# Units of seven products whose sums are added up in one PSUM region, with partial sums copied out by ScalarE

## The chip, the cores and the metric

One core of one Trainium2 chip runs the whole program: TensorE (PE) for the matmuls, VectorE (DVE), ScalarE (ACT), GpSimd (POOL) and SyncE (SP), which issues the loads. The metric is the device time of one execution in microseconds, lower is better; several runs are given by their median.

## What is computed

A trunk of two layers over 512 tokens of width 1024, all in float32. Each layer is a half-step SwiGLU FFN, a token mixer and a second half-step SwiGLU FFN; a final RMS norm follows. The change is inside the four FFNs:

```python
def swiglu(h, w_gate, w_up, w_down):
    return (jax.nn.silu(h @ w_gate) * (h @ w_up)) @ w_down

for i in range(DEPTH):
    x = x + 0.5 * swiglu(rms_norm(x, ffn1_norm[i]), ffn1_w_gate[i], ffn1_w_up[i], ffn1_w_down[i])
    ...
    x = x + 0.5 * swiglu(rms_norm(x, ffn2_norm[i]), ffn2_w_gate[i], ffn2_w_up[i], ffn2_w_down[i])
```

The hidden width is 2816, eleven blocks of 256 columns.

## The kernel before, in words

Every float32 operand is split into a high part (rounded to fp32r by a ScalarE copy) and a low part (a VectorE difference), and every product of two operands is three matmuls: high by high, high by low, low by high. Activations are kept transposed: channels on the partitions, the 512 tokens along the free axis.

An FFN is cut by hidden blocks into three parts of three, four and four (PART_PAIRS, L111). A hidden block needs two units, an even one for the gate (result in the tile gs) and an odd one for up (tile us). In the first part a unit is plain: 48 matmuls of 512 columns (L556 to L576). In the other two a unit is done by the Strassen-Winograd scheme: the weight block (1024 by 256) and the input (512 tokens by 1024) are cut into two by two blocks, and seven products of half size replace eight. Each product is four steps of 128 channels by three matmuls, 12 matmuls of 256 columns (L618); a unit of seven is 84 of them. A part of this kind is a row of eight units (n0 to n0+7) and then four w_down units (d = 0 to 3) of 48 matmuls that add the part's contribution to x. There are two such parts in each FFN and four FFNs, so 64 units of seven in all.

Even units write the PSUM tiles psum0 and side0, odd ones psum1 and side1, two banks each. The weight sums T1 to T4 (VectorE, t_sums, L1601), high parts (ScalarE: hi_b1 for B11 and B21, hi_t123 for T1, T2, T3, hi_rest for T4 and B22; L1070 to L1085) and low parts (VectorE: lo_first and lo_rest, L1614 and L1623) of a unit are made one or two units ahead. Each engine works its instructions in the written order and waits on semaphores: product_done and unit_done are raised by TensorE, part_made and split_made by VectorE when weight parts stand. SP loads the 1 MB weight block of unit n+2 when unit n-1 is done (the table free7 at L404), since three raw buffers go round.

In the last unit of a row there is no next unit to prepare. There split_d(k, 0) stands in place of it: ScalarE (L1093) and VectorE (L1631) split the first w_down block, 128 by 2048 elements.

The combination of the products before: the seven products lie in seven PSUM regions. ScalarE copies P1 out (L1128), VectorE adds P1 to two of the others (L1658), then U2 to two more (L1663), makes the corner (L1664), and after the unit the remaining half (L1670); after an odd unit it multiplies gate and up (L1674). ScalarE takes the Silu of the gate unit in one instruction of 1024 columns (L1041) during the up unit, and makes the high part of the product (L1091), VectorE its low part (L1576).

Of the kernel before, what the change touches and what calls it, by code (L numbers as in the profile page):

```python
# [25 lines left out]
P = 128  # L26
# [49 lines left out]
def trunk(nc, x, ffn1_norm, ffn1_w_gate, ffn1_w_up, ffn1_w_down, mix_norm, w_in, b_gate, b_ln_g,  # L76
# [46 lines left out]
    with ExitStack() as ctx:  # L123
# [40 lines left out]
        hi7_1 = [at(f"hi7_1{a}", (80 - 16 * a) * KB_, 7 * Q, F32R) for a in range(2)]  # L164
        u2, p1_copy = wide[:, 0:HALF], wide[:, HALF:2 * HALF]
        u34 = acc

# [128 lines left out]
        t_made = sem("t_made")  # L296
        p1_copied = sem("p1_copied")
        part_made = sem("part_made")
# [235 lines left out]
        def _(pe):  # L534
# [82 lines left out]

            def product(o, col, x, w_h, w_l):  # L618

                for k in range(KH):  # L620
                    b = slice((x * KH + k) * HALF, (x * KH + k + 1) * HALF)
                    for n, (l, r) in enumerate(((w_h, s_hi), (w_h, s_lo), (w_l, s_hi))):
                        mm = nc.tensor.matmul(o[:, col:col + HALF], l(k), r[:, b], start=k == 0 and n == 0,  # L623
                                              stop=k == KH - 1 and n == 2)
                return mm

            def unit7(n, s0):

                s = n % 2
                o, o2 = begin(s), begin_side(s)  # L630
                _, w_lo_, _, t, hi = buffers7(n, s0)
                m = counts["unit7"].now()
                counts["unit7"].next()

                def w(at_col):
                    return lambda k: hi[:, at_col + k * P:at_col + (k + 1) * P]

                def t_lo(at_col):
                    return lambda k: t[:, at_col + k * P:at_col + (k + 1) * P]

                def b_lo(h, c):
                    return lambda k: w_lo_[:, ((h * KH + k) * 2 + c) * P:((h * KH + k) * 2 + c + 1) * P]

                pe.wait_ge(part_made, 3 * m + 1)
                product(o2, 2 * HALF, A11_, w(B11_), b_lo(0, 0)).then_inc(product_done, 1)
                product(o, HALF, A12_, w(B21_), b_lo(1, 0)).then_inc(product_done, 1)
                pe.wait_ge(part_made, 3 * m + 2)
                product(o, 0, S2_, w(T2_), t_lo(T2_)).then_inc(product_done, 1)
                product(o, 2 * HALF, S3_, w(T3_), t_lo(T3_)).then_inc(product_done, 1)
                product(o, 3 * HALF, S1_, w(T1_), t_lo(T1_)).then_inc(product_done, 1)  # L650
                pe.wait_ge(part_made, 3 * m + 3)
                product(o2, 0, A22_, w(T4_), t_lo(T4_)).then_inc(product_done, 1)
                unit()
                product(o2, HALF, S4_, w(B22_), b_lo(1, 1)).then_inc(unit_done, 1)

# [301 lines left out]
        def _(act):  # L957
# [72 lines left out]
            def ffn(layer, gain, last):  # L1030
# [50 lines left out]
                def hi_rest(n):  # L1081
# [3 lines left out]
                    hi(tile7(w, B22_), blocks(w_raw)[:, 1, :, 1, :])  # L1085

                def up_hi(i):
                    counts["ev1"].next()
                    counts["se1"].next()
                    act.wait_ge(act_made, counts["act"].next())  # L1090
                    nc.scalar.activation(pair(act_hi, i), us[:, :], ACT.Copy).then_inc(act_hi_made, 1)  # L1091
# [17 lines left out]
                for b, (p0, p1) in enumerate(PART_PAIRS):  # L1109
                    n0, k = PART_AT[b], 2 * (p1 - p0)  # L1110
                    if b > 0:
                        for n in range(n0, n0 + k):
                            m = counts["unit7"].now()
                            counts["unit7"].next()
                            if n == n0:

                                done(n - 1)
                                hi_b1(n + 1)
                                hi_t123(n + 1)
                            elif n % 2:  # L1120

                                counts["ev0"].next()
                                act.wait_ge(side_evacuated[0], counts["se0"].next())
                                silu()
                            else:
                                up_hi((n - n0) // 2 - 1)
                            act.wait_ge(product_done, 6 * m + 1)
                            nc.scalar.activation(p1_copy, side[n % 2][:, S:S + HALF], ACT.Copy).then_inc(p1_copied, 1)  # L1128
                            if n < n0 + k - 1:
                                if n > n0:  # L1130
                                    done(n - 1)
                                hi_rest(n + 1)
                            else:
                                split_d(k, 0)
                            if n < n0 + k - 2:
                                act.wait_ge(product_done, 6 * m + 2)
                                hi_b1(n + 2)
                                act.wait_ge(product_done, 6 * m + 5)
                                hi_t123(n + 2)
                            counts["unit"].next()  # L1140
                        up_hi(p1 - p0 - 1)
                    final = b == len(PART_PAIRS) - 1
# [77 lines left out]
            for layer in range(DEPTH):  # L1220
# [85 lines left out]
                counts["se0"].next(ATT)  # L1306
                counts["sd1"].next()

                def head_hi(n):
# [91 lines left out]
        def _(dve):  # L1401
            counts = {k: Count() for k in ("unit", "hi", "step", "h_hi", "sq", "acc", "side0", "side1", "std", "rstd",
                                           "silu", "act_hi", "gelu", "ln_std", "yc_hi", "yb_hi", "exp",
                                           "head", "gate", "merged", "pooled", "y", "half", "scored_b", "unit7",
                                           "l0", "l1", "l2", "s_hi", "t", "acc_hi")}
            counts |= {k: Count(1) for k in ("ev0", "ev1", "se0", "se1")}
# [123 lines left out]
            def ffn(layer, own, gain, last):  # L1530
# [43 lines left out]
                def act_lo_part(i):  # L1574
                    dve.wait_ge(act_hi_made, counts["act_hi"].next())
                    nc.vector.tensor_tensor(pair(act_lo, i), us[:, :], pair(act_hi, i).bitcast(F32),  # L1576
                                            ALU.subtract).then_inc(act_ready, 1)

                def inner(i):
# [16 lines left out]
                    dve.wait_ge(silu_made, counts["silu"].next())  # L1596
                    nc.vector.tensor_tensor(us[:, :], us[:, :], gs[:, :], ALU.mult).then_inc(act_made, 1)
                    act_lo_part(i)
                    behind_pair(i)

                def t_sums(n):  # L1601
                    w_raw, w_lo_, t, t_lo, w = buffers7(n, s0)
                    i = index7(n) % 3
# [5 lines left out]
                    i_.then_inc(t_made, 1)  # L1609
                    dve.wait_ge(t_made, counts["t"].next())  # L1610
                    nc.vector.tensor_tensor(tile7(t, T4_), b[:, 1, :, 0, :], tile7(t, T2_), ALU.subtract).then_inc(t_made, 1)
                    dve.wait_ge(t_made, counts["t"].next())
# [27 lines left out]

                def two_halves(t):
                    return t.rearrange("p (h t) -> p h t", h=2)

                def twice(t):
                    return t.unsqueeze(1).broadcast_to([P, 2, HALF])

                def unit7(b, n, n0, k, pending):
                    s = n % 2
                    m = counts["unit7"].now()
                    counts["unit7"].next()  # L1650
                    dst = us if s else gs
                    if n < n0 + k - 1:
                        lo_first(n + 1)
                    else:
                        split_d(k, 0)
                    dve.wait_ge(product_done, 6 * m + 3)
                    dve.wait_ge(p1_copied, m + 1)
                    chain(nc.vector.tensor_tensor(wide[:, :].rearrange("p (q t) -> p q t", t=HALF)[:, 0:3 + 4 * s:2 + 4 * s, :],  # L1658
                                                  two_halves(psum[s][:, 0:S]), twice(p1_copy), ALU.add))
                    if n < n0 + k - 1:  # L1660
                        lo_rest(n + 1)
                    dve.wait_ge(product_done, 6 * m + 5)
                    chain(nc.vector.tensor_tensor(two_halves(u34[:, :]), two_halves(psum[s][:, S:2 * S]), twice(u2), ALU.add))  # L1663
                    evac(s, nc.vector.tensor_tensor(dst[:, 3 * HALF:], psum[s][:, 3 * HALF:], u34[:, 0:HALF], ALU.add))  # L1664
                    if pending is not None:
                        act_lo_part(pending)
                    if n < n0 + k - 2:
                        t_sums(n + 2)
                    done()
                    v_ = side_out(s, nc.vector.tensor_tensor(dst[:, HALF:3 * HALF], side[s][:, 0:S], u34[:, :], ALU.add))  # L1670
                    if s == 1:
                        dve.wait_ge(side_evacuated[1], v_)
                        dve.wait_ge(silu_made, counts["silu"].next())
                        nc.vector.tensor_tensor(us[:, :], us[:, :], gs[:, :], ALU.mult).then_inc(act_made, 1)  # L1674

                for i in range(PART_PAIRS[0][1]):
                    inner(i)
                for b, (p0, p1) in enumerate(PART_PAIRS):
                    n0, k = PART_AT[b], 2 * (p1 - p0)
                    if b > 0:  # L1680
                        pending = None
                        for n in range(n0, n0 + k):
                            unit7(b, n, n0, k, pending)
                            pending = (n - n0) // 2 if n % 2 else None
                        act_lo_part(p1 - p0 - 1)
                    final = b == len(PART_PAIRS) - 1
# [384 lines left out]
```

## Time and profile before

| | |
|---|---|
| median of 3 runs | 2287.36 us (2287.18 to 2287.74) |
| profiled execution | span 2285.9 us from its first to its last instruction; its time stands for a run of 2287.36 us, with 1.46 us around the span |
| TensorE busy | 2275.0 us |
| VectorE busy | 1529.1 us |
| ScalarE busy | 849.6 us |
| mean granted TensorE clock | 0.999 |
| moved by DMA | 222.68 MB, mean 97 GB/s |

Matmuls are pipelined: a row's duration reaches from its start to its modelled end, and the next one starts earlier. How fast TensorE runs is read from the distance of starts. Times in timelines are microseconds from the start of the span.

### The profile page before, as it was taken

What the parts mean: (1) busy time and instruction counts of PE and PEld (TensorE: products, weight loads), DVE (VectorE), ACT (ScalarE), POOL (GpSimd) and SP (SyncE); (2) the same over time, 40 slices, a digit from 0 to 9 for tenths busy, and PEclk for the clock granted to TensorE, in tenths of its full rate; (3) what the DMA queues carried; (4) which work ended last, traced back from release to release, by engine and by line L of the source; (5) the groups of instructions that cost most, each with busy time, mean ns of one, the idle gap of its engine ahead of it and who ended that gap; (6) DMA issues with size and microseconds to landing.
All of it is one profiled execution on the core that took longest, in us unless ns stands there. A gap on an engine that the chain in (4) does not pass through costs nothing.

```text
span 2285.9 us, 31530 instructions
## 1 busy us (share of the span) xinstructions
PE 2275.0 (100%) x13549; PEld 1998.1 (87%) x13549; DVE 1529.1 (67%) x1721; ACT 849.6 (37%) x937; POOL 30.8 (1%) x70
## 2 busy tenths in 40 slices
PE   9999999999999999999999999999999999999998
PEld 7898998888888888989888989889888888899897
DVE  6895977455544568959668959665554355698694
ACT  5343433323522334424334434332244224344342
POOL 5000000000000000000000000000000000000000
PEclk9999999999999999999999999999999999999999
DMA  5324233322222423323223333332212333233232
GB/s 162 97 93 129 75 111 115 93 74 66 79 83 87 129 85 100 111 92 112 94 90 112 94 111 94 110 115 84 83 51 79 96 118 99 79 108 128 75 113 72
DMA packets 231393, 222.68 MB, mean 97 GB/s; under 512 B 4208, under 2 KB 229600, under 8 KB 231264
## 3 DMA queue, kind: packets, MB, share of 16 engines
q1 hardware_dynamic: 225744, 215.29, 30.0%
q10 hardware_dynamic: 5520, 5.51, 0.7%
q8 instruction: 100, 1.64, 0.3%
q14 instruction: 29, 0.24, 0.0%
HBM read 218.69 MB, written 2.10 MB: 97 GB/s over the span
## 4 chain that ended last, share of the span: by engine, by line
PE 99%; DVE 1%; ACT 0%; issue 0%; DVEq 0%; POOL 0%; POOLq 0%
PE psum L571 56%; PE psum L623 16%; PE side L623 12%; PE psum L837 6%; PE psum L771 2%; PE side L571 1%; PE psum L583 1%; PE side L894 1%; PE side L854 1%; PE side L874 0%; PE side L879 0%; PE side L781 0%; PE side L753 0%; PE side L862 0%; PE psum L698 0%; PE side L792 0%
## 5 line engine op out<-in xcount | busy, mean ns | idle before, releaser
L571 PE MATMUL psum<-h_hi,w_hi 128*128 128x512 f32 x944 | 369.5, 391 | 0.2 <-DVE wide L1446 0.2
L571 PE MATMUL psum<-h_hi,w_lo 128*128 128x512 f32 x944 | 367.4, 389 | 0.0
L571 PE MATMUL psum<-h_lo,w_hi 128*128 128x512 f32 x944 | 367.3, 389 | 0.0
L1424 DVE TENSOR_TENSOR w_lo<-raw,w_hi 128x2048 fp32r<-128x2048 f32 (+2 forms) x127 | 248.4, 1956 | 100.2 <-ACT w_hi L970 99.4
L970 ACT ACTIVATE w_hi<-raw 128x2048 fp32r<-128x2048 f32 (+2 forms) x127 | 208.6, 1642 | 246.9 <-PE psum L571 219.8
L623 PE MATMUL psum<-s_hi,hi 128*128 128x256 f32 x1024 | 289.8, 283 | 0.0
L623 PE MATMUL psum<-s_lo,hi 128*128 128x256 f32 x1024 | 289.8, 283 | 0.0
L571 PE MATMUL psum<-act_hi,w_lo 128*128 128x512 f32 x704 | 273.9, 389 | 0.0
L1068 ACT ACTIVATE hi<-t_sum 128x1536 fp32r<-128x1536 f32 (+1 forms) x128 | 134.2, 1055 | 264.7 <-DVE t_sum L1608 264.7
L571 PE MATMUL psum<-act_hi,w_hi 128*128 128x512 f32 x576 | 224.1, 389 | 0.0
L571 PE MATMUL psum<-act_lo,w_hi 128*128 128x512 f32 x576 | 224.1, 389 | 0.0
L623 PE MATMUL psum<-s_hi,t_lo 128*128 128x256 f32 x768 | 217.3, 283 | 0.0
L623 PE MATMUL side<-s_lo,hi 128*128 128x256 f32 x768 | 217.3, 283 | 0.0
L623 PE MATMUL side<-s_hi,hi 128*128 128x256 f32 x768 | 217.3, 283 | 0.0
L571 PEld LDWEIGHTS psum<-h_hi,w_hi 128*128 128x128 f32 x944 | 177.2, 188 | 37.8 <-issue 0.7
L571 PEld LDWEIGHTS psum<-h_lo,w_hi 128*128 128x128 f32 x944 | 177.2, 188 | 37.3 <-issue 0.7
L571 PEld LDWEIGHTS psum<-h_hi,w_lo 128*128 128x128 f32 x944 | 177.2, 188 | 36.8
L623 PEld LDWEIGHTS psum<-s_hi,hi 128*128 128x128 f32 x1024 | 196.6, 192 | 0.0
L623 PEld LDWEIGHTS psum<-s_lo,hi 128*128 128x128 f32 x1024 | 196.6, 192 | 0.0
L1489 DVE SCALAR_TENSOR_TENSOR xT<-psum,xT 128x1024 f32<-128x1024 f32 x53 | 64.9, 1224 | 139.6 <-PE psum L571 139.3
L571 PEld LDWEIGHTS psum<-act_hi,w_lo 128*128 128x128 f32 x704 | 132.1, 188 | 27.4
L623 PEld LDWEIGHTS side<-s_hi,hi 128*128 128x128 f32 x768 | 147.4, 192 | 0.3
(272 smaller groups left out, 4342.2 us busy)
## 6 DMA issues: line engine op xcount, KB each, us to landing
raw<-in_ffn_w_up_dram SPq DMA_DIRECT2D x44, 1024.0 KB, 5.4
raw<-in_ffn_w_gate_dram SPq DMA_DIRECT2D x43, 1024.0 KB, 5.4
raw<-in_w_in_dram SPq DMA_DIRECT2D x42, 1024.0 KB, 5.3
raw<-in_ffn_w_down_dram SPq DMA_DIRECT2D x32, 1024.0 KB, 5.2
raw<-in_ffn_w_down_dram SPq DMA_DIRECT2D x16, 768.0 KB, 4.5
raw<-in_w_in_dram SPq DMA_DIRECT2D x24, 512.0 KB, 4.2
raw<-in_w_out_dram SPq DMA_DIRECT2D x8, 1024.0 KB, 5.3
raw<-in_w_proj_b_dram SPq DMA_DIRECT2D x8, 512.0 KB, 3.5
```

Source lines behind the costliest of these rows:

```text
L571: mm = nc.tensor.matmul(dst[:, c * S:(c + 1) * S], l[:, a], r[:, b], start=first and k == ks[0] and n == 0, stop=last and k == ks[-1] and ...
L583: mm = nc.tensor.matmul(o, l[:, k * P:(k + 1) * P], r[:, k * S:(k + 1) * S], start=(k == 0 and n == 0), stop=(k == KD - 1 and n == 2))
L623: mm = nc.tensor.matmul(o[:, col:col + HALF], l(k), r[:, b], start=k == 0 and n == 0, stop=k == KH - 1 and n == 2)
L771: mm = nc.tensor.matmul(d, l[:, k * S + t * P:k * S + (t + 1) * P], r[:, b], start=(k == 0 and m == 0), stop=(k == KD - 1 and m == 2))
L837: mm = nc.tensor.matmul(psum[0][:, c * S:(c + 1) * S], l[:, k * UNIT_N + c * P:k * UNIT_N + (c + 1) * P], r[:, k * S:(k + 1) * S], start=( ...
L854: nc.tensor.matmul(outs[b][h * HQ:(h + 1) * HQ, col:col + k1 - k0], t[rows_of(b), q + h * HQ:q + (h + 1) * HQ], t[rows_of(b), k + k0:k + k ...
L894: mm = nc.tensor.matmul(side[1][rows_of(b), KEYS + q0:KEYS + q1], v[:, col:col + HEAD_DIM], pT[b][:, c0:c0 + q1 - q0], start=(m == 0), sto ...
L970: nc.scalar.activation(w_hi[s][:, 0:k * n], raw[s][:, 0:k * n], ACT.Copy).then_inc(hi_made, 1)
L1068: nc.scalar.activation(dst, src, ACT.Copy).then_inc(hi_made, 1)
L1424: nc.vector.tensor_tensor(w_lo[s][:, a], raw[s][:, a], w_hi[s][:, a].bitcast(F32), ALU.subtract).then_inc(split_made, 1)
L1489: i_ = nc.vector.scalar_tensor_tensor(x_, src, scale, x_, ALU.mult, ALU.add)
```

## The change

TensorE now adds products in place. P1 opens a region of psum (columns 0 to 255), S2 by T2 is added to it (U2), S3 by T3 (U3), and A22 by T4 last; S1 by T1 (P5) opens a region of side, and S4 by B22 is added to it; A12 by B21 has one to itself. Between, ScalarE copies P1, U2 and P5 to SBUF, and TensorE waits for each copy before it goes on adding to the region (product_copied), and for VectorE's corner before the last product (corner_made). ScalarE also takes the last region out (take_last) and does the Silu in three pieces. VectorE adds the corner and, after the sixth product, two blocks at once. Its first weight sums of unit n+2 now stand ahead of the corner, the last one behind it. The order of the seven products changes. Load order, w_down units and plain units stay.

```diff
-            def product(o, col, x, w_h, w_l):
+            def product(o, col, x, w_h, w_l, add=False):
...
-                        mm = nc.tensor.matmul(o[:, col:col + HALF], l(k), r[:, b], start=k == 0 and n == 0,
-                                              stop=k == KH - 1 and n == 2)
+                        mm = nc.tensor.matmul(o[:, col:col + HALF], l(k), r[:, b], start=not add and k == 0 and n == 0,
+                                              stop=k == KH - 1 and n == 2, skip_group_check=True)
...
                 pe.wait_ge(part_made, 3 * m + 1)
-                product(o2, 2 * HALF, A11_, w(B11_), b_lo(0, 0)).then_inc(product_done, 1)
-                product(o, HALF, A12_, w(B21_), b_lo(1, 0)).then_inc(product_done, 1)
+                product(o, 0, A11_, w(B11_), b_lo(0, 0)).then_inc(product_done, 1)
                 pe.wait_ge(part_made, 3 * m + 2)
-                product(o, 0, S2_, w(T2_), t_lo(T2_)).then_inc(product_done, 1)
-                product(o, 2 * HALF, S3_, w(T3_), t_lo(T3_)).then_inc(product_done, 1)
-                product(o, 3 * HALF, S1_, w(T1_), t_lo(T1_)).then_inc(product_done, 1)
+                product(o2, 2 * HALF, S1_, w(T1_), t_lo(T1_)).then_inc(product_done, 1)
+                pe.wait_ge(product_copied, 3 * m + 1)
+                product(o, 0, S2_, w(T2_), t_lo(T2_), add=True).then_inc(product_done, 1)
+                product(o2, 0, A12_, w(B21_), b_lo(1, 0)).then_inc(product_done, 1)
+                pe.wait_ge(product_copied, 3 * m + 2)
+                product(o, 0, S3_, w(T3_), t_lo(T3_), add=True).then_inc(product_done, 1)
+                unit()
+                pe.wait_ge(product_copied, 3 * m + 3)
+                product(o2, 2 * HALF, S4_, w(B22_), b_lo(1, 1), add=True).then_inc(product_done, 1)
                 pe.wait_ge(part_made, 3 * m + 3)
-                product(o2, 0, A22_, w(T4_), t_lo(T4_)).then_inc(product_done, 1)
-                unit()
-                product(o2, HALF, S4_, w(B22_), b_lo(1, 1)).then_inc(unit_done, 1)
+                pe.wait_ge(corner_made, m + 1)
+                product(o, 0, A22_, w(T4_), t_lo(T4_), add=True).then_inc(unit_done, 1)
...
+                def copy_product(to, from_, products):
+                    act.wait_ge(product_done, products)
+                    nc.scalar.activation(to, from_, ACT.Copy).then_inc(product_copied, 1)
+                def take_last(n):
+                    done(n)
+                    t, f = (us, ACT.Copy) if n % 2 else (gs, ACT.Silu)
+                    nc.scalar.activation(t[:, HALF:2 * HALF], psum[n % 2][:, 0:HALF], f).then_inc(evacuated[n % 2], 1)
+                    counts[f"ev{n % 2}"].next()
...
+                            copy_product(p1_copy, psum[n % 2][:, 0:HALF], 6 * m + 1)
+                            if n == n0:
                                 hi_t123(n + 1)
-                            elif n % 2:
...
+                            elif n % 2 == 0:
                                 up_hi((n - n0) // 2 - 1)
-                            act.wait_ge(product_done, 6 * m + 1)
-                            nc.scalar.activation(p1_copy, side[n % 2][:, S:S + HALF], ACT.Copy).then_inc(p1_copied, 1)
+                            copy_product(u2, psum[n % 2][:, 0:HALF], 6 * m + 3)
+                            copy_product(p5_copy, side[n % 2][:, 2 * HALF:3 * HALF], 6 * m + 2)
                             if n < n0 + k - 1:
-                                if n > n0:
-                                    done(n - 1)
                                 hi_rest(n + 1)
                             else:
                                 split_d(k, 0)
...
+                    if pending is not None:
+                        times_gate()
                     if n < n0 + k - 1:
                         lo_first(n + 1)
                     else:
                         split_d(k, 0)
-                    dve.wait_ge(product_done, 6 * m + 3)
-                    dve.wait_ge(p1_copied, m + 1)
-                    chain(nc.vector.tensor_tensor(wide[:, :].rearrange("p (q t) -> p q t", t=HALF)[:, 0:3 + 4 * s:2 + 4 * s, :],
-                                                  two_halves(psum[s][:, 0:S]), twice(p1_copy), ALU.add))
+                    if n > n0:
+                        done()
+                    if n < n0 + k - 2:
+                        t_sums_first(n + 2)
+                    dve.wait_ge(product_done, 6 * m + 5)
+                    dve.wait_ge(product_copied, 3 * m + 3)
...
+                    nc.vector.tensor_tensor(dst[:, 3 * HALF:], psum[s][:, 0:HALF], p5_copy, ALU.add).then_inc(corner_made, 1)
+                    counts[f"ev{s}"].next()
+                    if n < n0 + k - 2:
+                        t_sum_last(n + 2)
                     if n < n0 + k - 1:
                         lo_rest(n + 1)
-                    dve.wait_ge(product_done, 6 * m + 5)
-                    chain(nc.vector.tensor_tensor(two_halves(u34[:, :]), two_halves(psum[s][:, S:2 * S]), twice(u2), ALU.add))
-                    evac(s, nc.vector.tensor_tensor(dst[:, 3 * HALF:], psum[s][:, 3 * HALF:], u34[:, 0:HALF], ALU.add))
+                    dve.wait_ge(product_done, 6 * m + 6)
+                    side_out(s, nc.vector.tensor_tensor(two_blocks(dst), two_blocks(side[s][:, :]), two_halves(wide[:, 0:S]), ALU.add))
                     if pending is not None:
                         act_lo_part(pending)
```

## Rows read from the trace of the kernel before

**Rows 1.** The page: span, TensorE's busy time, and the ended-last chain by engine

```profile
span 2285.9 us, 31530 instructions
...
PE 2275.0 (100%) x13549; PEld 1998.1 (87%) x13549; DVE 1529.1 (67%) x1721; ACT 849.6 (37%) x937; POOL 30.8 (1%) x70
...
PE 99%; DVE 1%; ACT 0%; issue 0%; DVEq 0%; POOL 0%; POOLq 0%
```

**Rows 2.** That chain in order of time: start, length, what

```profile
193.55 43.55 PE psum L571 x192
```

**Rows 3.** Timeline of TensorE (start, duration, line, operation): a product boundary, a last unit

```profile
155.83 0.28 PE L623 MATMUL psum<-s_hi,raw_lo 128*128 128x256 f32 x1
155.95 0.28 PE L623 MATMUL psum<-s_hi,hi 128*128 128x256 f32 x1
...
183.31 0.28 PE L623 MATMUL side<-s_hi,hi 128*128 128x256 f32 x1
...
193.27 0.28 PE L623 MATMUL side<-s_hi,raw_lo 128*128 128x256 f32 x1
```

**Rows 4.** Timeline of ScalarE in that last unit

```profile
185.68 0.37 ACT L1128 ACTIVATE wide<-side 128x256 f32<-128x256 f32 x1
185.94 1.91 ACT L1068 ACTIVATE hi_d<-raw 128x2048 fp32r<-128x2048 f32 x1
```

**Rows 5.** Timeline of VectorE in that last unit and behind it

```profile
187.88 2.29 DVE L1636 TENSOR_TENSOR w_lo<-raw,hi_d 128x2048 fp32r<-128x2048 f32 x1 [3.20 <-ACT hi_d L1068]
190.09 0.68 DVE L1658 TENSOR_TENSOR wide<-psum,wide 128x512 f32<-128x512 f32 x1
...
193.59 0.69 DVE L1670 TENSOR_TENSOR wide<-side,acc 128x512 f32<-128x512 f32 x1 [1.63 <-PE side L623]
...
196.67 1.23 DVE L1576 TENSOR_TENSOR act_lo<-wide,act_hi 128x1024 fp32r<-128x1024 f32 x1 [1.13 <-ACT act_hi L1091]
```

**Rows 6.** VectorE's groups by form, 112 to 194 us: busy, mean ns | idle before

```profile
L1620 DVE TENSOR_TENSOR t_lo<-t_sum,hi 128x1536 fp32r<-128x1536 f32 x7 | 12.3, 1752 | 0.0
L1617 DVE TENSOR_TENSOR raw_lo<-raw,hi 128x1024 fp32r<-128x1024 f32 x7 | 8.5, 1218 | 0.0
...
L1674 DVE TENSOR_TENSOR wide<-wide 128x1024 f32<-128x1024 f32 x3 | 3.7, 1225 | 0.1
...
L1664 DVE TENSOR_TENSOR wide<-psum,acc 128x256 f32<-128x256 f32 x8 | 3.4, 424 | 0.3
```

**Rows 7.** A load's issue, landing of all loads of L389, one load at 1282.92

```profile
163.34 0.37 SPq L389 DMA_DIRECT2D raw<-in_ffn_w_up_dram  x1
...
DMA to landing us min/median/max: 5.0/5.4/9.4
...
raw<-in_ffn_w_gate_dram SPq DMA_DIRECT2D x1, 1024.0 KB, 6.4
```

**Rows 8.** Timeline of VectorE: two weight sums

```profile
172.50 1.22 DVE L1606 TENSOR_TENSOR t_sum<-raw 128x1024 f32<-128x1024 f32 x1
173.75 0.69 DVE L1608 TENSOR_TENSOR t_sum<-t_sum,raw 128x512 f32<-128x512 f32 x1
```

**Rows 9.** Timelines of VectorE and TensorE in attention

```profile
504.70 1.12 DVE L1908 SCALAR_TENSOR_TENSOR qk<-psum,rstd 128x512 f32<-128x512 f32 x1 [1.14 <-PE psum L583]
...
506.54 0.39 PE L837 MATMUL psum<-h_hi,w_hi 128*128 128x512 f32 x1
506.86 0.53 PE L854 MATMUL side<-qk 64*64 64x384 f32 x1
```

**Rows 10.** Timeline of TensorE behind its wait at 36 us

```profile
36.45 0.50 PE L571 MATMUL psum<-h_hi,w_hi 128*128 128x512 f32 x1 [0.23 <-DVE wide L1446]
36.78 0.39 PE L571 MATMUL psum<-h_lo,w_hi 128*128 128x512 f32 x1
```

**Rows 11.** TensorE's pause at 28 us; windows: busy by engine, granted clock, DMA

```profile
28.24 1.12 PE L598 MATMUL side<-acc,ones 128*128 128x512 f32 x2 [1.26 <-DVE acc L1769]
...
28.00:32.00 4.00, 3.76 (x15) 2.76 (x16) 3.30 (x4) 1.76 (x3) 3.57 (x5) 1.00 0.10 12
```

More of the change, by code:

```diff
@@ L164, in trunk @@
         hi7_1 = [at(f"hi7_1{a}", (80 - 16 * a) * KB_, 7 * Q, F32R) for a in range(2)]
-        u2, p1_copy = wide[:, 0:HALF], wide[:, HALF:2 * HALF]
-        u34 = acc
+        p1_copy, u2, p5_copy = wide[:, 0:HALF], wide[:, HALF:2 * HALF], acc[:, 0:HALF]
         x_in = at("x_in", M, TILES * D)
@@ L296, in trunk @@
         t_made = sem("t_made")
-        p1_copied = sem("p1_copied")
+        product_copied = sem("product_copied")
+        corner_made = sem("corner_made")
         part_made = sem("part_made")
@@ L1085, in hi_rest, with silu_rest @@
                     hi(tile7(w, B22_), blocks(w_raw)[:, 1, :, 1, :])
+                def copy_product(to, from_, products):
[6 more added lines that the diff above has]
+                    counts[f"ev{n % 2}"].next()
+                def silu_rest():
+                    nc.scalar.activation(gs[:, 0:HALF], gs[:, 0:HALF], ACT.Silu)
+                    nc.scalar.activation(gs[:, 2 * HALF:], gs[:, 2 * HALF:], ACT.Silu).then_inc(silu_made, 1)
                 def up_hi(i):
-                    counts["ev1"].next()
-                    counts["se1"].next()
                     act.wait_ge(act_made, counts["act"].next())
@@ L1118, in ffn @@
                                 hi_b1(n + 1)
-                                hi_t123(n + 1)
-                            elif n % 2:
[L1122 to L1125, printed above, removed]
+                            else:
+                                take_last(n - 1)
+                                act.wait_ge(side_evacuated[1 - n % 2], counts[f"se{1 - n % 2}"].next())
+                                if n % 2:
+                                    silu_rest()
+                            copy_product(p1_copy, psum[n % 2][:, 0:HALF], 6 * m + 1)
+                            if n == n0:
+                                hi_t123(n + 1)
+                            elif n % 2 == 0:
                                 up_hi((n - n0) // 2 - 1)
-                            act.wait_ge(product_done, 6 * m + 1)
-                            nc.scalar.activation(p1_copy, side[n % 2][:, S:S + HALF], ACT.Copy).then_inc(p1_copied, 1)
+                            copy_product(u2, psum[n % 2][:, 0:HALF], 6 * m + 3)
+                            copy_product(p5_copy, side[n % 2][:, 2 * HALF:3 * HALF], 6 * m + 2)
                             if n < n0 + k - 1:
-                                if n > n0:
-                                    done(n - 1)
                                 hi_rest(n + 1)
@@ L1135, in ffn @@
                             if n < n0 + k - 2:
-                                act.wait_ge(product_done, 6 * m + 2)
+                                act.wait_ge(product_done, 6 * m + 4)
                                 hi_b1(n + 2)
@@ L1140, in ffn @@
                             counts["unit"].next()
+                        take_last(n0 + k - 1)
+                        counts["se1"].next()
                         up_hi(p1 - p0 - 1)
@@ L1307, in _ @@
                 counts["sd1"].next()
+                counts["se1"].next(4)
                 def head_hi(n):
@@ L1404, in _ @@
                                            "head", "gate", "merged", "pooled", "y", "half", "scored_b", "unit7",
-                                           "l0", "l1", "l2", "s_hi", "t", "acc_hi")}
+                                           "l0", "l1", "l2", "s_hi", "t", "acc_hi", "act", "act_lo")}
             counts |= {k: Count(1) for k in ("ev0", "ev1", "se0", "se1")}
@@ L1577, in act_lo_part @@
                                             ALU.subtract).then_inc(act_ready, 1)
+                    counts["act_lo"].next()
                 def inner(i):
@@ L1597, in inner @@
                     nc.vector.tensor_tensor(us[:, :], us[:, :], gs[:, :], ALU.mult).then_inc(act_made, 1)
+                    counts["act"].next()
                     act_lo_part(i)
@@ L1601, in t_sums, with t_sums_first @@
                 def t_sums(n):
+                    t_sums_first(n)
+                    t_sum_last(n)
+                def t_sums_first(n):
                     w_raw, w_lo_, t, t_lo, w = buffers7(n, s0)
@@ L1610, in t_sums, with t_sum_last @@
                     dve.wait_ge(t_made, counts["t"].next())
+                def t_sum_last(n):
+                    w_raw, w_lo_, t, t_lo, w = buffers7(n, s0)
+                    b = blocks(w_raw)
                     nc.vector.tensor_tensor(tile7(t, T4_), b[:, 1, :, 0, :], tile7(t, T2_), ALU.subtract).then_inc(t_made, 1)
@@ L1639, in split_d, with two_blocks, times_gate, unit7 @@
                         counts["l0"].next(16)
[L1641 to L1647, printed above, removed]
+                def two_blocks(t):
+                    return t.rearrange("p (q t) -> p q t", t=HALF)[:, 0:3:2, :]
+                def times_gate():
+                    dve.wait_ge(evacuated[1], counts["ev1"].now())
+                    dve.wait_ge(side_evacuated[1], counts["se1"].now())
+                    dve.wait_ge(silu_made, counts["silu"].next())
+                    nc.vector.tensor_tensor(us[:, :], us[:, :], gs[:, :], ALU.mult).then_inc(act_made, 1)
+                    counts["act"].next()
+                def unit7(n, n0, k, pending):
                     s = n % 2
@@ L1655, in unit7, with two_halves @@
                         split_d(k, 0)
-                    dve.wait_ge(product_done, 6 * m + 3)
-                    dve.wait_ge(p1_copied, m + 1)
-                    chain(nc.vector.tensor_tensor(wide[:, :].rearrange("p (q t) -> p q t", t=HALF)[:, 0:3 + 4 * s:2 + 4 * s, :],
-                                                  two_halves(psum[s][:, 0:S]), twice(p1_copy), ALU.add))
+                    if n > n0:
[4 more added lines that the diff above has]
+                    dve.wait_ge(product_copied, 3 * m + 3)
+                    dve.wait_ge(act_made, counts["act"].now())
+                    dve.wait_ge(act_ready, counts["act_lo"].now())
+                    nc.vector.tensor_tensor(dst[:, 3 * HALF:], psum[s][:, 0:HALF], p5_copy, ALU.add).then_inc(corner_made, 1)
+                    counts[f"ev{s}"].next()
+                    if n < n0 + k - 2:
+                        t_sum_last(n + 2)
                     if n < n0 + k - 1:
                         lo_rest(n + 1)
-                    dve.wait_ge(product_done, 6 * m + 5)
-                    chain(nc.vector.tensor_tensor(two_halves(u34[:, :]), two_halves(psum[s][:, S:2 * S]), twice(u2), ALU.add))
-                    evac(s, nc.vector.tensor_tensor(dst[:, 3 * HALF:], psum[s][:, 3 * HALF:], u34[:, 0:HALF], ALU.add))
+                    dve.wait_ge(product_done, 6 * m + 6)
+                    side_out(s, nc.vector.tensor_tensor(two_blocks(dst), two_blocks(side[s][:, :]), two_halves(wide[:, 0:S]), ALU.add))
                     if pending is not None:
                         act_lo_part(pending)
[L1667 to L1674, printed above, removed]
+                def two_halves(t):
+                    return t.rearrange("p (h t) -> p h t", h=2)
                 for i in range(PART_PAIRS[0][1]):
@@ L1682, in ffn @@
                         for n in range(n0, n0 + k):
-                            unit7(b, n, n0, k, pending)
+                            unit7(n, n0, k, pending)
                             pending = (n - n0) // 2 if n % 2 else None
+                        done()
+                        times_gate()
                         act_lo_part(p1 - p0 - 1)
```

## The prediction

> **What bounds the kernel now.** I read the page's first and fourth part, then the chain of work that ended last in order of time, then the timelines of one unit of seven, engine by engine. TensorE is busy 2275.0 of 2285.9 us [rows 1] and the chain is 99% TensorE [rows 1]: no other engine's speed is in the end time, only what makes TensorE wait. Inside the units of seven it does not wait at all. A 256-column product matmul starts every 0.12 us, also across a product boundary at which the code waits for weight parts (155.83 to 155.95), and in the last unit of a part the first matmul starts at 183.31 and the 84th at 193.27 [rows 3], 83 steps of 0.12 with nothing between: 10.08 us a unit. So a product takes 12 x 0.12 = 1.44 us. The change keeps all 84 matmuls; the most it can give back in these units is nothing, and what it can cost is a wait that TensorE does not have today. I therefore follow its four new waits per unit: three on ScalarE's copies, one on VectorE's corner. Times below are counted from the first matmul of a unit.
>
> **What leaves and comes, off the path.** VectorE loses the two 512-column sums at L1658 and L1663 and keeps one like them plus a 256-column corner (0.42, [rows 6]); ScalarE gains the U2 copy, the P5 copy and the evacuation of one quarter, each like L1128's 0.37 [rows 4]; its Silu is cut in three. None of this is on the chain, and it lightens VectorE. I cost all of it at nothing in itself; what counts is where each now stands in its in-order queue.
>
> **Waits on the copies.** A product's last matmul starts 0.12 before the product ends and takes 0.28 [rows 3], so its result is there 0.16 after the end; a consumer starts about 0.04 later (the matmul at 193.27 lasts to 193.55, VectorE starts at 193.59, [rows 3, 5]). P1 is done at 1.60, its copy at 1.64 + 0.37 = 2.01, and TensorE needs it at 2.88, after the S1T1 product that was put between. U2 is done at 4.48, copied by 4.89, needed at 5.76 after A12B21. P5's copy follows by about 5.15 and is needed at 7.20. In each case S1T1, A12B21 or S3T3 hides it with 0.87 us or more; without them a copy would show whole, some 0.6 us each. Is a wait that is met this late free? The boundary above was met long before. The nearest row is in attention: VectorE's evacuation ends at 504.70 + 1.12 = 505.82 and the score matmul that waits for it starts at 506.86, 0.32 after the matmul before it [rows 9], against 0.227 for a 512-column matmul in a run of them (43.55 us for 192, [rows 2]); so at most 0.09 was lost with the wait met 1.04 ahead, and that is a change of matmul shape too. I take 0, as at the product boundary, and keep 0.09 per wait as the bad end (64 units x 3 x 0.09 = 17 us).
>
> **The wait on the corner, in an ordinary unit.** VectorE must add the corner after S3T3 (7.20 + 0.20 = 7.40) and before A22T4 at 8.64. Ahead of it in VectorE's queue now stand the first weight sums of unit n+2, moved forward past the corner, and behind them it waits for a load. SP issues that load when unit n-1 is done: at 163.34, 0.19 into the unit that began at 163.15 (183.31 less two units), and the median landing is 5.4 us later [rows 7]. So the sums start at 0.19 + 5.4 + 0.04 = 5.63, and take 1.25 (start to start, 172.50 to 173.75) and 0.69 + 0.04 [rows 8]: VectorE is free at 7.61, the corner stands at 8.03, TensorE could take it at 8.07 and needs it at 8.64. Margin 0.57 us. VectorE is there before the load: after the quarter that ScalarE evacuates by 0.57 an even unit has the gate product (1.23), lo_first (1.22 and 1.75) [rows 6], ending near 4.8. Behind the corner the last weight sum, lo_rest and the two blocks (0.73, 0.61, 0.61, 0.69 by the same rows' pace) run to about 10.7, 0.6 into the next unit; ScalarE waits for them ahead of the P1 copy, which has no work before 1.60. But loads vary. Of the 40 loads that feed such a unit (five per part, eight parts) three took 6.3 to 6.4 us, one of them at 1282.92 [rows 7]. With 6.4 the corner comes at 9.07, a stop of 0.43. After a stop comes a restart: the matmul at 36.45 that followed one was followed by the next 0.33 later [rows 10], 0.10 more than 0.227. So 3 x 0.53 = **1.6 us**. The ends are 0 (no late load) and 6 us (a dozen).
>
> **The last unit of each part.** Here is the step that decides. In the last unit ScalarE and VectorE have no next unit; in place of its parts stands split_d(k, 0), the split of the first w_down block, 2048 columns. On VectorE split_d(k, 0) stands ahead of the corner, in the old order as in the new. On ScalarE it stood behind the P1 copy; now it stands behind the copies of U2 and P5 and so behind the third product. Before: ScalarE starts it at 185.94, 2.63 into the unit [rows 4], VectorE takes its half from 187.88 and is free at 190.09, 6.78 into the unit [rows 5]; nobody on TensorE waited for that. After: U2's copy starts at 4.48 + 0.04 = 4.52; the next ScalarE instruction follows a copy 0.26 later (185.68 to 185.94), so P5's copy starts at 4.78 and split_d at 5.04, and ends 1.91 later at 6.95. VectorE starts 0.03 after that (187.85 to 187.88), at 6.98, and its next instruction follows 2.21 later (187.88 to 190.09): the corner runs from 9.19 to 9.61, and TensorE starts A22T4 at about 9.65 in place of 8.64. That is a stop of 1.01, with the restart 1.11 us. Its bounds: 0.9 if a release costs nothing and the restart too, 1.3 if the weights are loaded anew and releases cost twice. There are two parts with units of seven per FFN, four FFNs, so eight such stops: 8 x 1.11 = **8.9 us**. What comes behind is not late: w_down's first unit needs the last activation block only after 36 matmuls of 0.227 (8.2 us), while in the trace the same chain, from the unit's end over gate product and high part to the low part, runs from 193.59 to 196.67 + 1.23 = 197.90, 4.3 us [rows 5]. SP's load of the third w_down block waits for this split as well and goes out 2.4 later; it is used more than 20 us behind and lands in 5.4. No pause later in the chain can take the stop in, since TensorE has none.
>
> **The sum.** 8.9 + 1.6 = 10.5 us on the span of 2285.9, that is 2296.4; the median of the runs stands 1.46 above this span. Forecast **2297.9 us**.
>
> **The rivals.**
> - *TensorE's pitch falls, not slower.* Product matmuls start every 0.120 us, 6.6 ns more than half a 512-column one (0.227). If traffic from VectorE caused that, two fewer sums could shorten it; 5376 product matmuls make 5.4 us per ns, so from 118.0 ns down the eight stops are paid back. Against it: in the last unit VectorE stood idle for 3.20 us [rows 5] and the unit still took 10.08. With half of the 6.6 ns gone: 2297.9 - 17.7 = 2280.2. Chance 0.02.
> - *The change doesn't hold TensorE up as I read it*, because the corner's sums or the split come out earlier than their rows say: to stay within 0.2% (4.6 us, about what a measurement of this kernel can tell from no change) a stop must be under 0.57. At 0.3 each the time is 2287.4 + 2.4 = 2289.8. Against it: both 2048-column rows and their order are known. Chance 0.05.
> - *The clock falls after the stops.* In the trace TensorE paused some 1.26 us before 28.24 and the granted clock was 1.00 in the stretch behind it [rows 11], the 2.4 GHz level. If it fell to 1.2 GHz for just the product behind each stop, 1.44 would become 2.88: 8 x 1.44 = 11.5 more, 2309.4. Chance 0.03. The Trainium skill, "TensorE: Matmul & The Clock Gate", "A second HAM failure mode: psum-queue depth-cycling", warns of just this: short idles of TensorE between groups that share PSUM make the clock swing and cost throughput. By that rule the sum would be the 2309; this trace, at 1.00 behind its one such pause, does not agree.
> - *Every fed unit stops.* If landings were a whole 1.0 us later, or each new wait cost its 0.09, 17 to 21 us come on top: about 2317. Against: the median of 5.4 has 0.57 in hand, and boundaries with waits ran at 0.12. Chance 0.06.
>
> **How the numbers follow.** The forecast has 0.84. Its own range: stops of 0.9 without late loads give 2294.6; stops of 1.3 with three late loads 2299.4, with six to eight 2302. From 2293.5 to 2303 it holds most of 0.84, and the cases outside hold about 0.16, so the range is that. Slower by over 0.2%: forecast, clock and fed units, 0.93. Within 0.2%: 0.05. Faster: 0.02.
>
> **What would show it.** In the changed kernel's profile: TensorE waiting for VectorE's corner eight times, about 1 us each, at the end of each row of eight units; VectorE idle ahead of split_d's low part some 2.4 us longer into the unit; ScalarE's 2048-column copy near 5.0 in place of 2.6; at most a few stops of some 0.4 in ordinary units, behind late loads. It would be wrong if TensorE shows no wait there, if waits on the copies show, or if product matmuls start at another pitch than 0.12.

## The result and the profile after

The changed kernel takes 2299.7 us (median of 4 runs, 2299.49 to 2299.84) against 2287.27 before: a ratio of 1.0055, 95% interval 1.0040 to 1.0069. The forecast was 2297.9 in a range of 2293.5 to 2303.0, slower. The profiled execution's span grew from 2285.9 to 2298.1 us, by 12.2.

The page of the changed kernel, the same lines as [rows 1]:

```profile
span 2298.1 us, 31778 instructions
...
PE 2277.6 (99%) x13549; PEld 1998.8 (87%) x13549; DVE 1441.9 (63%) x1593; ACT 914.1 (40%) x1161; POOL 30.9 (1%) x70
...
PE 97%; DVE 1%; DMA 1%; issue 1%; ACT 0%; DVEq 0%; POOL 0%; POOLq 0%
```

The number of matmuls is the same, VectorE is 87 us less busy, ScalarE 65 us more, and none of this is in the time. What is new is that the chain leaves TensorE: 97% in place of 99%, and DMA and "issue" (time in which an engine waited for nothing that the profile shows) now have 1% each. Where it leaves it is in TensorE's waits (who was waited for: us in total, times, longest):

```profile
PE psum L623 <- DVE wide L1700: 9.6, 11, 1.0
PE psum L702 <- POOL ident L487: 1.7, 1, 1.7
PE side L598 <- DVE acc L1809: 1.3, 1, 1.3
PE psum L571 <- DVE wide L1466: 0.3, 1, 0.3
```

The last three were there before, in the first 40 us of the program. The first is new: eleven waits for L1700, VectorE's corner, and not one for a ScalarE copy. Eight of the eleven are in the last unit of a row. This is the first of them, on the three engines (timelines; the unit's first matmul starts at 183.44):

```profile
187.97 0.38 ACT L1094 ACTIVATE wide<-psum 128x256 f32<-128x256 f32 x1 [2.50 <-PE psum L623]
188.25 0.38 ACT L1094 ACTIVATE acc<-side 128x256 f32<-128x256 f32 x1
188.51 1.92 ACT L1072 ACTIVATE hi_d<-raw 128x2048 fp32r<-128x2048 f32 x1
...
190.46 2.29 DVE L1666 TENSOR_TENSOR w_lo<-raw,hi_d 128x2048 fp32r<-128x2048 f32 x1 [6.28 <-ACT hi_d L1072]
192.67 0.42 DVE L1700 TENSOR_TENSOR wide<-psum,acc 128x256 f32<-128x256 f32 x1
...
191.96 0.28 PE L623 MATMUL side<-s_hi,raw_lo 128*128 128x256 f32 x1
193.23 0.36 PE L623 MATMUL psum<-s_hi,hi 128*128 128x256 f32 x1 [0.99 <-DVE wide L1700]
193.42 0.28 PE L623 MATMUL psum<-s_lo,hi 128*128 128x256 f32 x1
```

Read it from ScalarE down. U2's copy starts 4.53 into the unit and the 2048-column split 5.07, where [rows 4] had it 2.63 in. VectorE, idle for 6.28 us (3.20 in [rows 5]), makes its half from 7.02 and the corner behind it from 9.23. TensorE starts its last product 1.27 us after the matmul before it, where 0.12 is usual, and the second one 0.19 after that: 1.15 + 0.07 = 1.22 us lost. Eight times that is 9.8 us.

The other three stops follow late landings of loads. One of them (VectorE and TensorE timelines; behind them the load issued at 248.54, KB and us to landing):

```profile
255.25 1.23 DVE L1632 TENSOR_TENSOR t_sum<-raw 128x1024 f32<-128x1024 f32 x1 [3.77 <-DMA raw<-in_ffn_w_up_dram]
256.51 0.69 DVE L1634 TENSOR_TENSOR t_sum<-t_sum,raw 128x512 f32<-128x512 f32 x1
257.24 0.43 DVE L1700 TENSOR_TENSOR wide<-psum,acc 128x256 f32<-128x256 f32 x1
...
256.87 0.28 PE L623 MATMUL side<-s_hi,raw_lo 128*128 128x256 f32 x1
257.81 0.36 PE L623 MATMUL psum<-s_hi,hi 128*128 128x256 f32 x1 [0.66 <-DVE wide L1700]
```

```profile
raw<-in_ffn_w_up_dram SPq DMA_DIRECT2D x1, 1024.0 KB, 6.6
```

The same reckoning gives 0.89 us here and 0.59 and 0.90 for the other two (loads of 6.3 and 6.6 us), 2.4 together. 9.8 + 2.4 = 12.2, all of the growth of the span. They feed the units 9, 12 and 28 of the 64 (counted from 0); the three loads that were late before, one of them in [rows 7], fed the units 17, 36 and 59. That there are three again is in part luck.

### The profile page after: what moved, and what is told of

It reads as the page before. It is cut to its first block, busy times and chain, and to the rows that moved or that the text cites. A ratio compares the mean times of both kernels' runs of the same rounds, so it can differ in the third digit from the quotient of the medians.

```text
span 2298.1 us, 31778 instructions
## 1 busy us (share of the span) xinstructions
PE 2277.6 (99%) x13549; PEld 1998.8 (87%) x13549; DVE 1441.9 (63%) x1593; ACT 914.1 (40%) x1161; POOL 30.9 (1%) x70
## 4 chain that ended last, share of the span: by engine, by line
PE 97%; DVE 1%; DMA 1%; issue 1%; ACT 0%; DVEq 0%; POOL 0%; POOLq 0%
PE psum L571 56%; PE psum L623 16%; PE side L623 11%; PE psum L841 6%; PE psum L775 2%; PE psum L583 1%; PE side L571 1%; PE side L898 1%; DMA raw<-in_ffn_w_gate_dram 1%; PE side L858 1%; PE side L883 0%; PE side L878 0%; PE side L785 0%; PE side L757 0%; DMA raw<-in_ffn_w_up_dram 0%
```

## The experiments

Six kernels, each the changed one with one or two edits. Theory A: TensorE loses time only where the corner is late, eight times behind the w_down split and now and then behind a late load. Rival B: the new scheme itself (adding on in one region, the waits, the last unit as such) is what costs.

**Corner ahead of the split on VectorE.**

```diff
                     if n < n0 + k - 1:
                         lo_first(n + 1)
-                    else:
-                        split_d(k, 0)
...
                     if n < n0 + k - 1:
                         lo_rest(n + 1)
+                    else:
+                        split_d(k, 0)
                     dve.wait_ge(product_done, 6 * m + 6)
```

> In the last unit of a row VectorE adds the corner ahead of its half of the w_down split, everything else as changed. If the eight long stops come from that split standing ahead of the corner (theory A), they go: 8 x 1.22 us, and about 2289.9 us are left, with the stops behind late loads (0 to 3 us) still there. VectorE's split then ends near 10.0 us into the unit, just as w_down wants it at 10.08, so up to 0.1 us per part may come back there. If what stops TensorE is the new wait itself, adding on in one region or anything else of the last unit (rival B), the eight stops stay and the time is 2299 to 2300.

Measured: 2291.2 us (10 runs, 2290.78 to 2291.55; ratio to before 1.0017, 1.0007 to 1.0026). TensorE's waits for the corner, and then VectorE's split and TensorE at the step from the first row's last unit to w_down:

```profile
PE psum L623 <- DVE wide L1698: 2.0, 3, 0.8
```

```profile
190.63 2.28 DVE L1666 TENSOR_TENSOR w_lo<-raw,hi_d 128x2048 fp32r<-128x2048 f32 x1
...
192.79 0.28 PE L623 MATMUL psum<-s_hi,t_lo 128*128 128x256 f32 x1
193.01 0.47 PE L571 MATMUL psum<-act_hi,hi_d 128*128 128x512 f32 x1
193.32 0.40 PE L571 MATMUL psum<-act_lo,hi_d 128*128 128x512 f32 x1
```

The same step in the kernel before:

```profile
193.27 0.28 PE L623 MATMUL side<-s_hi,raw_lo 128*128 128x256 f32 x1
193.39 0.40 PE L571 MATMUL psum<-act_hi,hi_d 128*128 128x512 f32 x1
193.62 0.40 PE L571 MATMUL psum<-act_lo,hi_d 128*128 128x512 f32 x1
```

The eight long stops are gone and the three behind late loads are left, so A holds; B, that the waits or the adding on as such make the long stops, falls. The result lies 1.3 above the expected 2289.9: w_down's first matmul comes 0.22 after the last product matmul in place of 0.12, and the next 0.31 in place of 0.23, 0.17 to 0.18 us a part or 1.4 in all. The split moved behind the corner is now itself a little late: it ends at 192.91, 0.10 before the matmul that waits for it, and so in each of the eight parts. The wait has moved, not only gone.

**ScalarE's split ahead of the U2 copy.**

```diff
+                            if n == n0 + k - 1:
+                                split_d(k, 0)
                             copy_product(u2, psum[n % 2][:, 0:HALF], 6 * m + 3)
                             copy_product(p5_copy, side[n % 2][:, 2 * HALF:3 * HALF], 6 * m + 2)
                             if n < n0 + k - 1:
                                 hi_rest(n + 1)
-                            else:
-                                split_d(k, 0)
```

> In the last unit ScalarE makes its half of the w_down split ahead of the U2 copy in place of behind the P5 copy; VectorE's order stays as changed, its split ahead of the corner. Theory A: ScalarE's split ends near 3.9, VectorE's near 6.2, the corner can start at 7.4 as in any unit; the eight stops go and about 2289.9 us are left. Theory A' (VectorE's order alone counts, whatever ScalarE does): the stops stay, 2299 to 2300. Rival B as before: 2299 to 2300.

Measured: 2289.67 us (10 runs, 2287.93 to 2290.64; ratio 1.0009, 1.0000 to 1.0018). ScalarE and VectorE in the first row's last unit:

```profile
185.57 1.90 ACT L1072 ACTIVATE hi_d<-raw 128x2048 fp32r<-128x2048 f32 x1
...
187.51 2.29 DVE L1666 TENSOR_TENSOR w_lo<-raw,hi_d 128x2048 fp32r<-128x2048 f32 x1 [3.12 <-ACT hi_d L1072]
191.11 0.42 DVE L1700 TENSOR_TENSOR wide<-psum,acc 128x256 f32<-128x256 f32 x1 [1.31 <-PE psum L623]
```

VectorE's order is that of the changed kernel, yet the corner now waits for TensorE (1.31 us), not TensorE for it. So the stop needs both orders, split ahead of the corner on VectorE and split behind the U2 copy on ScalarE, and either edit removes it. This one has no new wait at w_down. Here too three waits behind late loads are left in the trace, 1.9 us of waiting or 2.6 by the distance of starts.

**The load released by the sixth product.**

```diff
+                def sixth(n):
+                    sp.wait_ge(product_done, 6 * (m0 + n - (10 if n < 18 else 14) + 1))
...
-                free7 = {10: (done, 5), 11: (split_of, 9), 12: (split_of, 8), 13: (done, 10), 14: (done, 11), 15: (done, 12),
+                free7 = {10: (done, 5), 11: (split_of, 9), 12: (split_of, 8), 13: (sixth, 10), 14: (sixth, 11), 15: (sixth, 12),
```

(and so for the loads of units 16, 17 and 25 to 29).

> SP issues the load of unit n+2 when the sixth product of unit n-1 is done and not when the unit is done, 1.44 us earlier; B22, the last block read from that buffer, is now in the sixth product. If the three shorter stops come from late landings (theory A), they go and the eight long ones stay: 2299.7 - 2.4 = 2297.3 us, TensorE waiting for the corner 8 times. If they come from anything else, they stay: about 2299.7.

Measured: 2296.74 us (4 runs, 2296.35 to 2297.11; ratio 1.0041, 1.0026 to 1.0056). TensorE's waits for the corner:

```profile
PE psum L629 <- DVE wide L1706: 7.9, 8, 1.0
```

The three shorter stops are gone, the eight long ones stand at 0.98 to 0.99 each. The loads that had made them, 6.6, 6.3 and 6.6 us, landed in 5.2, 5.1 and 5.5 here, so the earlier issue took their lateness away and not only its effect. Another load was late, and no stop follows it (issued at 2041.26, KB and us to landing):

```profile
raw<-in_ffn_w_up_dram SPq DMA_DIRECT2D x1, 1024.0 KB, 6.8
```

The result lies 0.6 below the expected 2297.3, within what runs of one kernel differ by here (2286.54 to 2288.04 for the kernel before).

**Both edits**, the early split on ScalarE and the early load.

> Both edits, ScalarE's early split and the early load. Theory A has no stop left in the units of seven: the time of the kernel before, 2287.3 us, within 0.5, and not below it, since TensorE does the same matmuls at the same pitch. If the changed units cost something that shows in no stop (waits met late, pitch), the rest of it is what stands above 2287.3. If less load on VectorE sped up TensorE, it is below 2286.5.

Measured: 2287.17 us (11 runs, 2286.55 to 2288.02; the kernel before, run beside it, 2287.37; ratio 1.0000, 0.9991 to 1.0009). All of TensorE's waits:

```profile
PE psum L708 <- POOL ident L493: 1.7, 1, 1.7
PE side L702 <- DMA x_in<-in_x_dram: 0.7, 2, 0.5
PE side L604 <- DVE acc L1815: 0.7, 1, 0.7
PE psum L577 <- DVE wide L1472: 0.2, 1, 0.2
```

No wait is left in the units of seven, and the time is that of the kernel before: each of the 64 units again takes 10.08 us from its first matmul to the matmul behind its 84th. The waits on copies, met 0.8 us ahead or more, cost nothing that can be measured, and the smaller load on VectorE gives nothing back. This version ties with the kernel before; none that was run beats it.

**More work ahead of the corner in the last unit.** The first 512 columns of the split are made twice.

```diff
+                    if more:
+                        chain(nc.vector.tensor_tensor(lo[:, 0:more], raw[r][:, 0:more], w[:, 0:more].bitcast(F32), ALU.subtract))
                     nc.vector.tensor_tensor(lo[:, a], (raw7 if d == 1 else raw[r])[:, a], w[:, a].bitcast(F32),
                                             ALU.subtract).then_inc(split_made, 1)
...
-                        split_d(k, 0)
+                        split_d(k, 0, 512)
```

> In the last unit VectorE works one more 512-column difference ahead of the split, of work it does anyway (the first quarter of the low part, made twice), waited for before it goes on: 0.69 + 0.04 us. Theory A: every one of the eight stops grows by the whole of it, 1.22 to 1.95, and the time by 8 x 0.73 = 5.8 us to 2305.5. If the stop has another end (the copies, TensorE's own restart), the addition is hidden in part or whole: under 2303.

Measured: 2305.58 us (4 runs, 2305.46 to 2306.09; ratio 1.0079, 1.0063 to 1.0096). TensorE at the first long stop:

```profile
192.13 0.28 PE L623 MATMUL side<-s_hi,raw_lo 128*128 128x256 f32 x1
194.12 0.36 PE L623 MATMUL psum<-s_hi,hi 128*128 128x256 f32 x1 [1.71 <-DVE wide L1702]
```

The stop grew from 1.27 to 1.99 from start to start, by 0.72, and the time by 5.9 us, 0.73 for each of eight. What is added to VectorE's queue ahead of the corner in a last unit reaches the end of the program one for one.

**A copy in the open.** S2 by T2 directly behind P1, S1 by T1 after it.

```diff
-                product(o2, 2 * HALF, S1_, w(T1_), t_lo(T1_)).then_inc(product_done, 1)
                 pe.wait_ge(product_copied, 3 * m + 1)
                 product(o, 0, S2_, w(T2_), t_lo(T2_), add=True).then_inc(product_done, 1)
+                product(o2, 2 * HALF, S1_, w(T1_), t_lo(T1_)).then_inc(product_done, 1)
```

(ScalarE's U2 and P5 copies wait for the second and third product accordingly.)

> S2 by T2 comes right after P1, and S1 by T1 behind it, so nothing stands between P1 and the wait on its copy. The sums are the same. Prices the cover of a copy: TensorE would stop in each of the 64 units from the end of P1 until the copy is out, 0.16 to the result, 0.04 to the start, 0.38 the copy, 0.14 to TensorE and 0.07 of restart, 0.79 us. Theory A: 64 x 0.79 = 50 us on top, less the 2.4 of the late loads, which get room: about 2347. If TensorE's waits on copies cost more than the rows say, above 2352; if the copy is partly hidden by what stands in TensorE's queue, under 2340.

Measured: 2347.12 us (4 runs, 2346.3 to 2347.26; ratio 1.0260, 1.0243 to 1.0277). The end of one unit's first product, on TensorE and ScalarE, and TensorE's waits for ScalarE and for the corner:

```profile
157.62 0.28 PE L623 MATMUL psum<-s_hi,raw_lo 128*128 128x256 f32 x1
158.53 0.36 PE L623 MATMUL psum<-s_hi,hi 128*128 128x256 f32 x1 [0.62 <-ACT wide L1094]
...
158.00 0.38 ACT L1094 ACTIVATE wide<-psum 128x256 f32<-128x256 f32 x1 [1.11 <-PE psum L623]
```

```profile
PE psum L623 <- ACT wide L1094: 37.6, 64, 0.6
PE psum L623 <- DVE wide L1700: 5.7, 8, 0.7
```

Here a copy that nothing covers costs 0.79 us (0.91 from start to start, less the usual 0.12), and 0.07 of restart. In all 64 units TensorE now waits for it, 37.6 / 64 = 0.59 us in the mean: 0.59 + 0.28 (the matmul before) - 0.12 + 0.07 = 0.82, and 64 x 0.82 = 52.5 us. The late loads' 2.4 go (no load that feeds such a unit took more than 5.6 us in this trace), and the eight long stops shrank from 1.22 to 0.94, 2.2 less; that leaves 47.9, and 47.4 were measured. The expected time came out by luck in part: a stop costs a little more than its 0.79, and the long stops, which were taken as they stood, gave some back. Why they shrank stands in the trace. In the first row's last unit, whose first matmul starts at 189.04:

```profile
194.63 1.90 ACT L1072 ACTIVATE hi_d<-raw 128x2048 fp32r<-128x2048 f32 x1
...
198.35 0.28 PE L623 MATMUL side<-s_hi,raw_lo 128*128 128x256 f32 x1
199.34 0.36 PE L623 MATMUL psum<-s_hi,hi 128*128 128x256 f32 x1 [0.71 <-DVE wide L1700]
```

ScalarE's split starts 5.59 into the unit, 0.52 later than in the changed kernel, because P5's copy now waits for the third product; TensorE, held up by the first copy, comes to its last product 0.80 later. The difference, 0.28, is what each long stop lost.

## Why the prediction was right

- **The bound.** TensorE sets the time and had no wait to give back: right. With all stops out the time is that of before, and VectorE's lighter load (87 us in the changed kernel) came to nothing.
- **Waits on copies cost nothing.** Right: eleven waits in the changed kernel, none on a copy, and with both edits a ratio of 1.0000. The bad end of 0.09 a wait did not come. The cover was worth more than the 0.6 us named: 0.82 in the mean with the cover gone.
- **The corner in an ordinary unit.** Right that a median load leaves room and a late one does not; three stops were forecast and three came, gone with the earlier load. That the count came out is in part luck, since other loads were late than before. Mis-sized: 1.6 us was the term, 2.4 was measured. The landings were 6.3 to 6.6, and the way from VectorE's end to TensorE's start is longer than taken (next point), which also leaves 0.48 us of the forecast margin of 0.57 in the median of the 40 units.
- **The last unit of each part.** The term that decided. Forecast for VectorE's corner: 9.19 to 9.61 into the unit; measured 9.23 to 9.65 (192.67 and 193.09 less 183.44). Forecast 1.11 us a stop, 8.9 in all; measured 1.22 and 9.8. What was mis-sized is the release of TensorE: VectorE ends at 193.09 and TensorE starts at 193.23, 0.14 later in place of 0.04, which was taken from a release in the other direction; the restart cost 0.07 and not 0.10. The Trainium skill, "Perfetto Trace Analysis", "Summary: the profiler window per engine type", says that a TensorE row ends at an estimate and that the propagation of semaphores stands in no row. The two lags, 0.04 behind a matmul and 0.14 ahead of one, fit that: the first is counted from such an estimated end, the second from the end of a VectorE row, and so the one could not stand for the other.
- **The rivals.** The pitch did not fall: product matmuls start 0.12 apart in the changed kernel too. "Not held up" fell with the first trace. Every fed unit stopping did not happen: 3 of 40. The clock did not fall either. The windows around the first stop (columns as in [rows 11]):

```profile
190.00:193.00 3.00, 2.24 (x19) 2.04 (x17) 2.54 (x2) 0.43 (x1) 0.00 (x0) 1.00 0.00 0
193.00:196.00 3.00, 2.77 (x18) 2.58 (x19) 1.28 (x3) 0.38 (x1) 0.00 (x0) 1.00 0.71 204
```

The granted clock is 1.00 in the stretch with the stop and in the next, the 2.4 GHz level. The Trainium skill's warning ("TensorE: Matmul & The Clock Gate", "A second HAM failure mode: psum-queue depth-cycling") tells of a kernel that cycles through PSUM banks and idles shortly, but frequently, between groups of matmuls, so that its clock swings. Eight rare stops are another case, so the 2309 that the prediction took from it does not follow from the page, and the one pause before is little evidence against it. A closer test is the run with 64 stops of 0.8 us: there too the granted clock is 0.999 in the mean, as in the kernel before, and the 47 us are accounted for by the stops alone.

## What to carry to other kernels

Where one engine is busy end to end and keeps all of its work, as here, a change that relieves the others has no wait to take away; the best version here tied. What such a change can lose is found by following each new wait to the instructions that stand ahead of its releaser in that engine's queue, the rare last iteration first. Here a split that had stood harmlessly ahead of an addition became the end of a chain over three engines, because the change put it behind two more copies on ScalarE, and so behind TensorE's third product, and made TensorE's last product wait for the addition. A cover has a margin: the corner's half a microsecond was enough for the median load and not for the late ones, and reordering the products had already freed the buffer earlier than the code used.

## What the runs showed of the hardware

The way from a VectorE row's end to a waiting matmul's start is 0.14 us behind the corner and 0.10 behind the 2048-column split (the run with the corner ahead of the split); from the end of ScalarE's copy it is 0.15 (158.38 to 158.53). A TensorE stop costs 0.07 us more at its second matmul. A wait that is met in time costs nothing even when it is met narrowly: in two ordinary units of the changed kernel the corner ended 0.28 and 0.30 us before the product that waits for it, and the starts stayed 0.12 apart.

Which loads land late follows a pattern. Take the loads that feed the corner's sums, 40 to a trace, in the six traces in which they are issued at the unit's end (before, changed, and all experiments without the early load). Of these 240 loads, 15 took 6.2 to 7.0 us: three in the kernel before, and in the changed kernel and three of its variants the same three each time. Beside each of the 15 a packet of 16 KB of the queue named "instruction" started 2.4 to 4.2 us after the load's issue. Among the other 225 one had such a packet near that stretch, at 4.23, and landed in 5.1; a load of 5.4 us in the kernel before (issued at 247.20) had its packet only at 4.59. In these traces, then, lateness goes with the moment of that packet. With the early load it does not do so as plainly: one load in each of those two traces took 6.7 to 6.8 us, its packet had started 0.2 and 0.8 us after the issue, and other loads with a packet as early landed in 5.0 to 6.1. That the packet makes loads late was not tried.
